# A hybrid trunk with expert retrieval on one core: conditioning on four column groups, norm and recurrence in steps, units packed into places by load

### Which function is being tuned?

```python
def run_trunk(x, c, ...):                                   # one layer
    mod = jax.nn.silu(c) @ w_ada + b_ada                    # (9 rows) x 1024 x 6144: "ada"
    sh1, sc1, g1, sh2, sc2, g2 = jnp.split(mod, 6, axis=-1)
    h = modulate(rmsnorm(x, norm1), sh1, sc1)
    u, xb, yb, gate_logits = split(h @ w_in)                # 1024 x 5120
    pooled = trailing_means(u) - u                          # "pool"
    y_a = (grouped(pooled, pool_mix) * pool_scale) @ w_branch_a      # "mix", "ba"
    xc = causal_conv(xb)                                    # "conv"
    r, i = sigmoid(xc @ w_rg + b_rg), sigmoid(xc @ w_ig + b_ig)      # "rgig"
    log_a = -8 * r * softplus(-lru_lambda); a = exp(log_a)
    bx = sqrt(-expm1(2 * log_a)) * i * xc                   # "rates"
    hs = scan(h = a * h + bx)                               # "lru"
    y_b = (hs * gelu(yb)) @ w_branch_b                      # "bb"
    g_a, g_b = split(sigmoid(gate_logits + b_gate))         # "mg"
    x = x + g1 * ((g_a * y_a + g_b * y_b) @ w_out)          # "out"
    h = modulate(rmsnorm(x, norm2), sh2, sc2)
    # PEER: 8 heads; queries h @ w_q, scores against 2 x 128 keys, top 16 of each, top 16 of 256 sums
    act = gelu(einsum('nd,nhkd->nhk', h, expert_u[idx])); wts = softmax(best) * act
    x = x + g2 * einsum('nhk,nhkd->nd', wts, expert_v[idx])
    return rmsnorm(x, final_norm)
```

### Which lines change?

It does four things. The conditioning product writes four column groups of the array (32 output rows each, two of the eight row blocks summed in each), so that each group holds a partial sum; a matmul with the matrix `fold` adds the four where the transpose was, and the bias is one row of the group buffer. Only ten conditioning blocks stay ahead of group 0's trunk; the fourteen others follow one by one behind every third unit of it. The norm is cut into the units norm, scale and shift, and the recurrence into rates and lru; sigmoid is written as tanh of half the argument, with the factors 1/2 moved into other operations. Group 1's units go to places by a table of loads of three engines and by the units that they depend on, instead of evenly.

```diff
+def norm_units(g, which):
+    return [(kind, g, which) for kind in ("norm", "scale", "shift")]
 def mixer_units(g):
     if g == 0:
+        for c in range(8):
+            units += [("xb", g, c), ("conv", g, c)]
         units += [("yb", g, 0), ("yb", g, 1)] + [("rgig", g, q) for q in range(4)]
         for q in range(4):
-            units += [("yb", g, c) for c in range(2 + 2 * q, 4 + 2 * q) if c < 8] + [("lru", g, q)]
+            units += [("rates", g, q)] + [("yb", g, c) for c in range(2 + 2 * q, 4 + 2 * q) if c < 8] + [("lru", g, q)]
...
-        for q in range(4):
-            units += [("conv", g, 2 * q), ("conv", g, 2 * q + 1), ("yb", g, q)]
-        units += [("rgig", g, 0), ("rgig", g, 1), ("lru", g, 0), ("rgig", g, 2), ("lru", g, 1), ("mg", g, 0), ("mg", g, 1),
-                  ("rgig", g, 3), ("lru", g, 2), ("mg", g, 2), ("mg", g, 3), ("lru", g, 3)]
+        units += [("xb", g, c) for c in range(8)] + [("u", g, c) for c in range(6)] + [("yb", g, c) for c in range(4, 8)]
+        units += [("conv", g, c) for c in range(3)] + [("yb", g, 0)] + [("conv", g, c) for c in range(3, 6)] + [("yb", g, 1)]
+        units += [("conv", g, c) for c in range(6, 8)]
+        units += [("rgig", g, 0), ("rgig", g, 1), ("rates", g, 0), ("yb", g, 2), ("yb", g, 3), ("lru", g, 0), ("rates", g, 1),
+                  ("rgig", g, 2), ("rgig", g, 3), ("u", g, 6), ("lru", g, 1), ("rates", g, 2), ("u", g, 7), ("lru", g, 2),
+                  ("rates", g, 3), ("mg", g, 0), ("mg", g, 1), ("lru", g, 3), ("mg", g, 2), ("mg", g, 3)]
...
+RATE, DEBT, SAVED = (5.6, 3.2, 4.6), (1.0, 3.0, 5.0), (5.6, 4.0, 4.6)
+def pack(units, places, first):
+    at = {unit: n for n, place in enumerate(places) for unit in place}
+    n, left = first, list(RATE)
     for unit in units:
-        place = max(place, first + int(before * (last - first) / total))
-        if sum(len(products_of(u)) for u in places[place] + [unit]) > NBANK:
-            place += 1
+        earliest = max([n] + [at[u] + gap for u, gap in before(unit) if u in at])
+        while True:
+            fits = all(not c or left[e] - sum(LOADS[u[0]][e] for u in places[n]) >= c - DEBT[e] for e, c in enumerate(LOADS[unit[0]]))
+            banks = sum(len(products_of(u)) for u in places[n] + [unit])
+            if n >= earliest and fits and banks <= NBANK:
+                break
+            left = [RATE[e] + min(SAVED[e], left[e] - sum(LOADS[u[0]][e] for u in places[n])) for e in range(3)]
+            n += 1
...
 def schedule():
-    start = [[("ada", 0, i)] for i in range(8)] + [[("modT", 0, 0)], [("ada", 0, 8), square], [norm], [("ada", 0, 9)]]
-    start += [[("ada", 0, i)] for i in range(10, 20)] + [[("modT", 0, 1)]] + [[u] for u in inputs + mixer_units(0)]
-    start += [[("ada", 0, 20)], [("ada", 0, 21)], [("tok", 0, 0)]]
+    start = [[("ada", 0, i)] for i in range(8)] + [[("modT", 0, 0), ("square", 0, 0)], [norm], [("ada", 0, 8)], [scale], [("ada", 0, 9)], [shift]]
+    later = [("ada", 0, i) for i in range(10, 24)]
+    for n, unit in enumerate(mixer_units(0)):
+        start.append([unit])
+        if n % 3 == 2 and later:
+            start.append([later.pop(0)])
+            if later and later[0][2] == 20:
+                start.append([("modT", 0, 1)])
+    start += [[("tok", 0, 0)]]
...
-    early = queries[8:] + [("tok", 1, 0), square, norm] + copied
-    spread(early, places, 0, COPY_PLACES)
+    lay([("tok", 1, 0)] + queries[8:], places, 0, 0, 1, 1, 2, 3, 4, 5, 5)
+    lay([("square", 1, 0)] + norm_units(1, 0), places, 4, 6, 7, 8)
...
+    pack(units[:conv], places, 9)
+    pack(units[conv:], places, 24)
-    spread(mixer_units(1) + tail, places, COPY_PLACES, DENSE_PLACES)
-    spread([("ada", 0, 22), ("ada", 0, 23)], places, 20, 30)
-    spread(queries[8:], places, PAIR0[2], PAIR0[2] + 16)
+    pack(queries[:4] + choice, places, places.index(next(p for p in places if ("shift", 1, 1) in p)) + 1)
+    ready = next(n for n, p in enumerate(places) if choice[0] in p)
+    pack([("tok", 2, 0), ("tok", 3, 0), ("tok", 4, 0)], places, ready - 2)
+    pack(queries[4:], places, ready + 1)
...
             def ada(i):                                     # TensorE
-                for k in range(KT):
-                    ins = nc.tensor.matmul(bank[0:NR, 0:WB], silu_c[:, k, :], w[:, k, :], start=k == 0, stop=k == KT - 1)
+                for half in range(2):
+                    for q in range(4):
+                        k = 2 * q + half
+                        ins = nc.tensor.matmul(bank[32 * q:32 * q + 32, 0:WB], silu_c[:, k, :], w[:, k, :], start=half == 0, stop=half == 1,
+                                               tile_position=(0, 32 * q))
...
-                    ins = nc.tensor.transpose(bank[:, (j - first) * NR:(j - first + 1) * NR], mod_rows[:, j * P:(j + 1) * P], ident[0:NR, 0:NR])
+                    rows = mod_rows(j // 2)[:, j % 2 * P:(j % 2 + 1) * P]
+                    ins = nc.tensor.matmul(bank[:, (j - first) * NR:(j - first + 1) * NR], rows, fold[:, :], start=True, stop=True)
...
             def lru_gates(g, q):                            # ScalarE
-                        nc.scalar.activation(cols(dst, g)[:, c, :], bank[:, 0:n], ACT.Sigmoid, bias=vec(bias)[:, c:c + 1]).then_inc(taken["rgig"], 1)
+                        nc.scalar.activation(cols(dst, g)[:, c, :], bank[:, 0:n], ACT.Tanh, scale=0.5, bias=vec(bias)[:, c:c + 1]).then_inc(taken["rgig"], 1)
-            def lru(g, q):
+            def rates(g, q):
...
             def ada(i):                                     # VectorE
-                V.tensor_tensor(dst, bank[0:NR, 0:WB], bias, ALU.add).then_inc(taken["ada"], 1)
+                rows = mod_rows(i)
+                V.tensor_tensor(rows, rows, bank[:, 0:WB], ALU.add).then_inc(taken["ada"], 1)
```

More of the change, by code:

```diff
@@ L118, in mixer_units @@
         units += [("mg", g, c) for c in range(8)]
+        units += [("mix", g, q) for q in range(4)]
     else:
-        for q in range(4):
-            units += [("conv", g, 2 * q), ("conv", g, 2 * q + 1), ("yb", g, q)]
-        units += [("rgig", g, 0), ("rgig", g, 1), ("lru", g, 0), ("rgig", g, 2), ("lru", g, 1), ("mg", g, 0), ("mg", g, 1),
-                  ("rgig", g, 3), ("lru", g, 2), ("mg", g, 2), ("mg", g, 3), ("lru", g, 3)]
+        units += [("xb", g, c) for c in range(8)] + [("u", g, c) for c in range(6)] + [("yb", g, c) for c in range(4, 8)]
[4 more added lines that the diff above has]
+                  ("rates", g, 3), ("mg", g, 0), ("mg", g, 1), ("lru", g, 3), ("mg", g, 2), ("mg", g, 3)]
         for q in range(4):
             units += [("mg", g, 4 + q), ("pool", g, q)]
-    units += [("mix", g, q) for q in range(4)] + [("mg", g, c) for c in range(8, 16)]
+        units += [("mix", g, q) for q in range(4)]
+    units += [("mg", g, c) for c in range(8, 16)]
     units += [(k, g, c) for k in ("ba", "bb") for c in range(8)]
@@ L129, in mixer_units @@
         units += [("out", g, c), ("square", g, 1 + c)]
-    return units + [("norm", g, 1)]
+    return units + norm_units(g, 1)
 def query_units(g):
@@ L140, in choice_units @@
     return [(kind, t, y) for kind in ("keytop", "keyrest", "pairtop", "pairrest", "number", "index")]
[L143 to L151, removed]
-    for unit in units:
-        place = max(place, first + int(before * (last - first) / total))
-        if sum(len(products_of(u)) for u in places[place] + [unit]) > NBANK:
-            place += 1
-        places[place].append(unit)
-        before += max(weight_of(unit), 0.01)
+LOADS = {"xb": (5.4, 0, 0.5), "u": (5.4, 0, 0.5), "yb": (5.4, 0, 0.5), "conv": (0, 1.9, 0), "rgig": (2.7, 0, 2.1), "rates": (0, 0.8, 7.0),
+         "lru": (0, 5.3, 0), "mg": (5.4, 0, 0.5), "pool": (0, 3.0, 0), "mix": (2.7, 0, 1.0), "ba": (5.4, 0.5, 0), "bb": (5.4, 1.0, 0),
+         "out": (5.4, 0.5, 0), "square": (0, 0, 0.5), "norm": (5.4, 0.6, 1.8), "scale": (0, 6.2, 0), "shift": (0, 0, 4.9), "tok": (2.2, 0, 2.4),
+         "q": (5.4, 0, 0.5), "ada": (3.4, 0.4, 0), "keytop": (1.0, 3.7, 0), "keyrest": (0, 2.6, 0), "pairtop": (0, 2.3, 0),
+         "pairrest": (0, 2.9, 0), "number": (0, 2.6, 1.5), "index": (0, 4.3, 0)}
@@ new lines, with before @@
+RATE, DEBT, SAVED = (5.6, 3.2, 4.6), (1.0, 3.0, 5.0), (5.6, 4.0, 4.6)
+def before(unit):
+    kind, g, b = unit
+    return {"conv": [(("xb", g, b), 1)], "rgig": [(("conv", g, 2 * b + 1), 2)], "rates": [(("rgig", g, b), 1)],
+            "lru": [(("rates", g, b), 1), (("yb", g, 2 * b + 1), 1)], "mg": [(("lru", g, b // 2) if b < 8 else ("pool", g, 3), 1)],
+            "pool": [(("lru", g, 3), 1)], "mix": [(("pool", g, 3), 1)],
+            "ba": [(("mg", g, 15), 1), (("mix", g, 3), 2)], "out": [(("bb", g, 7), 1)], "norm": [(("square", g, 8 * b), 1)],
+            "scale": [(("norm", g, b), 1)], "shift": [(("scale", g, b), 1)], "xb": [(("shift", g, 0), 1)],
+            "q": [(("shift", g, 1), 1)], "keytop": [(("q", int(g > 1), 4 * b + 3), 1)]}.get(kind, [])
@@ new lines, in pack @@
+def pack(units, places, first):
```

(124 more changed lines are left out.)

41 lines of the change are left out of this document (17 added, 24 removed).

### What did one profiled run look like?

The page is one execution under the profiler, slowest core; times in us unless marked ns, Lnnn a source line. Parts: engine busy times, 40 slices in busy tenths (PEclk is TensorE's granted clock), DMA queues, the critical chain, the costliest instruction groups (busy, mean ns, idle before and its releaser), DMA issues.

```text
span 2100.7 us, 17171 instructions
## 1 busy us (share of the span) xinstructions
PE 1760.5 (84%) x5376; PEld 910.3 (43%) x5376; DVE 1320.2 (63%) x2949; ACT 1109.9 (53%) x2109; POOL 757.6 (36%) x582
## 2 busy tenths in 40 slices
PE   8999986599977799997979877877777778877776
PEld 3699974244433355554535322232322323323222
DVE  2352248687794876775775676667666667666544
ACT  1062023444347674234456566667666666666665
POOL 0000003144331234343334445544445454554663
PEclk9999999799998899999989999999999999999999
DMA  8756559599985699997999999999999999999996
GB/s 279 257 202 208 203 195 361 191 394 390 408 315 184 228 367 383 392 361 273 385 356 360 394 410 420 411 409 405 406 400 420 403 401 397 399 421 406 402 422 284
DMA packets 104659, 730.12 MB, mean 348 GB/s; under 512 B 12956, under 2 KB 13350, under 8 KB 16879
## 3 DMA queue, kind: packets, MB, share of 16 engines
q0 software_dynamic: 82976, 604.02, 71.9%
q1 hardware_dynamic: 20196, 122.34, 16.0%
q10 hardware_dynamic: 1396, 2.67, 0.4%
HBM read 725.92 MB, written 3.06 MB: 347 GB/s over the span
## 4 chain that ended last, share of the span: by engine, by line
PE 45%; DMA 27%; DVE 16%; ACT 8%; issue 2%; POOL 1%; DVEq 0%; SPq 0%; POOLq 0%; ACTq 0%
PE bank L570 23%; DMA t_uv_rows<-in_expert_uv,t_arena 22%; DVE t_uv_rows L1227 6%; PE v_sum L654 6%; PE v_sum L655 5%; PE bank L526 4%; ACT t_uv_rows L823 4%; DMA t_uv_rows<-in_expert_uv,t_idx 3%; PE v_sum L649 3%; PE v_sum L650 2%; DVE t_uv_rows L1235 2%; ACT t_wts L817 1%; PE bank L547 1%; POOL t_uv_rows L484 1%; DVE t_arena L1012 1%
## 5 line engine op out<-in xcount | busy, mean ns | idle before, releaser
L1227 DVE CUSTOM_DVE_ANT_0 t_uv_rows<-t_uv_rows,t_arena 128x1024 f32<-128x1024 f32 x384 | 468.9, 1226 | 354.6 <-DMA t_uv_rows<-in_expert_uv,t_arena 350.2
L484 POOL DMA_INDIRECT t_uv_rows<-in_expert_uv,t_arena x384 | 502.7, 1309 | 511.4 <-PE v_sum L650 320.3
L570 PE MATMUL bank<-t_arena,t_weights 128*128 128x192 f32 (+1 forms) x2560 | 648.7, 412 | 18.2 <-ACT t_arena L719 10.5
L823 ACT ACTIVATE t_uv_rows<-t_uv_rows,t_wts 128x1024 f32<-128x1024 f32 x480 | 551.2, 1148 | 15.7
L570 PEld LDWEIGHTS bank<-t_arena,t_weights 128*128 128x128 f32 x2560 | 456.5, 193 | 216.8 <-issue 68.1
L484 POOL DMA_INDIRECT t_uv_rows<-in_expert_uv,t_idx x192 | 253.8, 1322 | 806.4 <-DVEq L1212 307.6
L815 ACT ACTIVATE t_gelus<-t_dots 128x1 f32<-128x1 f32 x576 | 114.5, 199 | 638.3 <-DVE t_dots L1227 636.8
L654 PE MATMUL v_sum<-t_uv_rows,t_ident 128*128 128x512 f32 (+1 forms) x576 | 319.3, 637 | 117.8 <-DVE t_uv_rows L1235 66.0
L649 PE MATMUL v_sum<-t_uv_rows,t_ident 128*128 128x512 f32 x384 | 218.9, 653 | 151.1 <-ACT t_uv_rows L823 150.7
L655 PE MATMUL v_sum<-t_uv_rows,t_ident 128*128 128x512 f32 (+1 forms) x576 | 302.8, 608 | 0.0
L1227 DVE CUSTOM_DVE_ANT_0 t_uv_rows<-t_uv_rows,t_tok 128x1024 f32<-128x1024 f32 x192 | 230.6, 1221 | 69.2 <-DMA t_uv_rows<-in_expert_uv,t_idx 69.1
(11 more groups left out here) (194 smaller groups left out, 1024.7 us busy)
## 6 DMA issues: line engine op xcount, KB each, us to landing
t_weights<-in_w_in SPq DMA_DIRECT2D x40, 1024.0 KB, 5.4
t_weights<-in_w_ada SPq DMA_DIRECT2D x24, 1024.0 KB, 5.1
t_weights<-in_w_q SPq DMA_DIRECT2D x16, 1024.0 KB, 6.2
t_weights<-in_w_branch_a SPq DMA_DIRECT2D x8, 1024.0 KB, 7.7
t_weights<-in_w_branch_b SPq DMA_DIRECT2D x8, 1024.0 KB, 6.3
t_weights<-in_w_out SPq DMA_DIRECT2D x8, 1024.0 KB, 6.9
t_uv_rows<-in_expert_uv,t_arena POOLq DMA_INDIRECT x384, 9.6
t_weights<-in_keys_t SPq DMA_DIRECT2D x20, 256.0 KB, 7.4
```

The source lines that it names most:

```text
L484: pool.indirect_dma_start(out=row(r), out_offset=None, in_=A["expert_uv"], in_offset=bass.IndirectOffsetOnAxis(ap=idx_of(t)[:, n:n + 1], a ...
L570: ins = nc.tensor.matmul(bank[:, 0:n], w[:, k, j * P:(j + 1) * P], src[:, k, :], start=k == 0, stop=k == KT - 1)
L823: nc.scalar.activation(v, v, ACT.Copy, scale=wts[:, col(r)]).then_inc(scaled_done, 1)
L1227: V.tensor_tensor_reduce(out=u, in0=u, in1=h2_rows(t), scale=1.0, scalar=0.0, op0=ALU.mult, op1=ALU.add, accum_out=dots[:, col(r)]).then_i ...
```

### How long did it take before?

| | before |
|---|---|
| median of 3 runs | 2101.09 us (2098.1 to 2106.15) |
| the profiled execution: its time, its span | 2102.55 us, 2100.7 us |
| TensorE matmul busy (PE) | 1760.5 us, 84% |
| VectorE busy (DVE) | 1320.2 us, 63% |
| ScalarE busy (ACT) | 1109.9 us, 53% |
| GpSimd busy (POOL; issues the gathers) | 757.6 us, 36% |
| moved by DMA | 730.12 MB, 348 GB/s over the span; gathers 604.02 MB |
| chain that ended last | PE 45%, DMA 27%, DVE 16%, ACT 8% |

### Faster or slower?

The edit hardly moved the run time (-0.49%).

The changed kernel takes 2092.4 us (median of 7 runs) against 2103.18 us (2098.1 to 2112.57) for the kernel before in the same runs: a ratio of 0.9951 with a 95% interval of 0.993 to 0.9973, about 10 us less, where 2036 us were forecast.

The account below looks back on a forecast made before the run. TensorE was taken to bound the kernel to about 310 us, to run with holes to about 1060, then gathers to fill the DMA engines. 2101 - 23 (start) - 35 - 7 (group 1) = 2036 us, range 1990 to 2080.

Parts of the forecast that it names:

- a start: Until pair 0 starts, about 310 us: trunk start minus 39, later blocks plus 15, blocks 20 and 21 minus 7, filler plus 8.
- run 42 us shorter: Not a run number: forecast for group 1's trunk and first 96 pairs, 35 us of waits recovered and 7 from blocks leaving.
- an unchanged gather stage: From about 1060 us to the end: expert gathers fill the DMA engines (share 1.00, 408 GB/s) and the byte count stays.
- group 1's stretch: From about 310 to 1060 us: about a third to a half of TensorE's waits recovered, 35 us; blocks leaving, minus 7.
- the fourteen conditioning blocks between the trunk's units: In group 0's trunk: the later blocks return to TensorE's path at about 1.1 us each, plus 15 us.
- a filler more or less: Group 0's second norm loses blocks 20 and 21 as a filler, plus 8 us; their leaving the old place gives minus 7.
- The start of the trunk: Group 0's trunk begins near 48 us instead of 87, minus 39: first eight blocks about 31 us, stepped norm some 13.
- the worth of the column groups: In conditioning: a block costs about 0.9 us instead of 3.64; the first eight, limited by loads, take about 31 us.
- The fewer table loads: In group 1's stretch: with recurrence steps apart and places filled by load, they recover 35 us of TensorE's waits.
- The named way to lose: In the first 96 pairs: late pair sums and choices lose 30 us of gather time, giving about 2115 us; slower 0.06.

### Why the prediction missed

The forecast was 2036 us (1990 to 2080); the change took 2092.4 us. The forecast had three parts: a start, up to the first gather of expert rows, 23 us shorter; the stretch in which the trunk of the second group of tokens (group 1) and the first 96 pairs of gathers run 42 us shorter; and an unchanged gather stage. The start was the miss. It came out 18.8 us longer (first gather at 328.4 us instead of 309.6), and this is the main cause of the small gain. That the kernel became faster at all is owed to group 1's stretch; the start, a gain of 23 us in the forecast, had the wrong sign.

- **The step that failed: the fourteen conditioning blocks between the trunk's units were to cost their own 1.1 us each, 15 us in all, and a filler more or less.** Each needs a load of 1 MB, and the sum has no wait for it. From the trunk's start to the first gather the kernel before takes 222.3 us and the changed one 276.3, 54 us more where 16 were forecast. Nearly all lies between 52 and 163 us: the conditioning matmuls 15.3 us (as forecast), the second turning of the modulation 8.3 us, TensorE idle for 17.6 us, and trunk matmuls that took 65.5 us for 320 instructions instead of the 53.4 us that the kernel before's rate gives (85.6 us for 513). The waits, the slower matmuls and the turning are not in the forecast. The rows that these come from, of the kernel before (87 to 183 us):

```profile
L570 PE MATMUL bank<-t_arena,t_weights 128*128 128x192 f32 x513 | 85.6, 330 | 0.0
```

  and of the kernel after (52 to 163 us):

```profile
L620 PE MATMUL bank<-t_arena,t_weights 128*128 128x192 f32 x320 | 65.5, 370 | 17.3 <-DMA t_weights<-in_w_in 11.3 <-ACT t_arena L771 6.1
L574 PE MATMUL bank<-t_weights,t_silu_c 128*32 128x256 f32 x224 | 15.3, 396 | 5.5 <-DMA t_weights<-in_w_ada 5.5
L586 PE MATMUL bank<-t_fold,t_arena 128*128 128x9 f32 x48 | 8.3, 318 | 0.6 <-DVE t_arena L993 0.6
```

- **The main cause: the order of the blocks let the three-slot ring of weights run dry.** A load may start when the block three places earlier is done, and lands about 5 us later. "Behind every third unit" counts units that load nothing, such as the convolutions, so a conditioning block with 1.04 us of work came after only one or two trunk products (2.8 to 5.5 us) at first, and between the two halves of a trunk block. With the same fourteen blocks put behind every second complete weight block instead, TensorE was busy for 110.27 of the same 111 us, the first gather came 23 us earlier (305.2 us), and the kernel took 2071.3 us, a ratio of 0.9842 (0.9802 to 0.9881) to the kernel before. That is 23 of the 42 us by which the start missed. The other 19 us (305.2 us against the 286.6 us that the forecast implies) are mostly the next point and the 4 to 5 us by which the trunk starts late; the rest is not apportioned.
- **A term put at nothing: the turning by `fold`.** Adding the four groups' partial sums takes a matmul with `fold` where the kernel before has transposes. Of the kernel before, and then of the kernel after:

```profile
39.55 1.13 PE bank L536 x16
...
85.71 1.62 PE bank L536 x24
```

```profile
32.02 6.98 PE bank L586 x32
...
129.46 8.35 PE bank L586 x48
```

  That is 15.3 us in place of 2.75, and the clock falls with it. In the run with the better order, where TensorE waited for no load between 52 us and the turning, the granted clock was 1.00 ahead of the second turning and 0.63 in it, with TensorE busy for 8.87 of 9.5 us; the 64 trunk instructions behind it took 12.12 us instead of 10.60. The last two rows of the next point show it. No run settles why the clock falls there.
- **The lower clock was in part a consequence of the waits.** Ahead of the second turning, from 52 to 128 us, the granted clock was 0.88 in the changed kernel and 0.96 in the run without the waits, though both had nearly the same clock up to 52 us (0.71 and 0.66 from 25 to 52 us). The Trainium skill's page TensorE: Matmul & The Clock Gate, section HAM oscillation — how this bites in real kernels, describes a kernel whose compute is shorter than its wait for the next load and which so falls back to the lower clock each time. This trace agrees that such waits cost clock: 0.88 with them, 0.96 without. Of the 12.1 us of slower trunk matmuls some 8 us stand behind waits for loads (an estimate: 2.3 us are in the first products, slow in both kernels, and 2 us are behind the turning). The rows, of the changed kernel and then of the run without the waits:

```profile
52.00:128.00 76.00, 62.13 (x406) 53.68 (x410) 32.33 (x115) 24.18 (x55) 0.00 (x0) 0.88 0.58 223
```

```profile
52.00:128.00 76.00, 75.27 (x501) 70.44 (x502) 46.90 (x158) 38.81 (x88) 0.00 (x0) 0.96 0.66 241
128.00:170.00 42.00, 42.00 (x289) 39.35 (x291) 8.78 (x23) 9.67 (x22) 0.00 (x0) 1.00 0.75 274
171.00:180.50 9.50, 8.87 (x52) 8.88 (x50) 0.42 (x1) 0.00 (x1) 0.00 (x0) 0.63 0.58 220
```

- **The start of the trunk was forecast well, the worth of the column groups less so.** The trunk came at 52 us for a forecast 48 (before: 87), with the first eight blocks done at 31.4 us (forecast 31, before 39). The 4 us are accounted for by the first turning, 7.0 us where 16 transposes took 1.13 us, and by products at a clock of 0.71. A block did drop from 3.64 to 1.04 us of TensorE. The Trainium skill's page TensorE: Matmul & The Clock Gate, section Measured speedup vs the span model, gives 3.07 for four row tiles and 2.38 for three column tiles, of other sizes than here. The four column groups here ran 3.4 times faster (3.57 us on the whole array against 1.04). But putting the blocks back on the whole array cost only 22 us of the 61 that 24 such differences make: on the groups, TensorE waited 33.8 us for weights up to 330 us, on the whole array 15.0 us, and the turning took 15.3 us against 10.5. And with the start's order as before and the rest as changed, the twenty blocks ahead of the trunk were done 10 us earlier (75.4 us for 85.1), but the turning behind them took 10.4 us instead of 1.6, so the trunk started at 86.4 us. That run took 2071.2 us (ratio 0.9843), as little as the one with the better order (2071.3 us): at its start nothing is won or lost, and its gain is group 1's.
- **Group 1's stretch: right in direction, 10 us short.** It went from 751.0 to 719.1 us, -31.9 for a forecast -42. With the places and the order of group 1's units as before, and all else changed, it was 747.4 us, and the kernel took 2120.3 us (ratio 1.0085), so the packing with that order earned 28 us of it. The fewer table loads (113 to 84), which the forecast counted among the reasons, were worth no more than the remaining 3.6 us in that run, together with the split units and the two conditioning blocks taken out; what they are worth under the new places alone, no run shows. TensorE's waits for the norms (34.5 us before) fell away, those for the pair combination did not shrink: the row of the changed kernel, 320 to 1060 us, against 58.0 us before, is

```profile
PE v_sum L704 <- DVE t_uv_rows L1298: 69.9, 17, 15.5
```

- **The gather stage was unchanged, as forecast**: 1040.1 us before, 1041.6 after, DMA share 1.00 in both. What the first two stages gave or took did reach the end: +18.8 - 31.9 + 1.5 makes the -11.6 us of the span.
- **The named way to lose did not happen.** The packer was to crowd the early places and delay the gathers of the first 96 pairs. The last of them was issued 13 us earlier than before. The forecast's price for it, about 2115 us, does not follow from its own terms either: 30 us lost and 23 gained at the start give 2108.

### What carries over to other kernels?

A faster matmul shortens only what the array bounds: before pricing a block by its TensorE time, price its load through the ring, from the moment its slot comes free to its landing. Price also what puts the split sums together again: here 15.3 us in place of 2.75. When short blocks are threaded between long ones, count the blocks that share the ring, not the units in the list, and leave enough work between two short ones to cover a landing: here two blocks (10.6 us) covered 5 us, and one or two products (2.8 to 5.5 us) did not. An order that costs waits can cost the clock as well, so the loss is larger than the idle time that the profile shows (17.6 us idle, and by the estimate above some 8 us of slower matmuls).

### What did the hardware show that was not expected?

Turning the modulation by a matmul with a nine-column `fold` takes 8.3 us for 48 instructions, where 24 transpose instructions from nine partitions took 1.62 us. Its weight loads (PEld) fill that time: each has 128 x 128 elements and takes 273 ns, against 136 ns for the nine-partition loads of the transposes. Of the kernel after (52 to 163 us), and then of the kernel before (80 to 90 us):

```profile
L586 PEld LDWEIGHTS bank<-t_fold,t_arena 128*128 128x128 f32 x48 | 8.3, 273 | 1.1 <-DVE t_arena L993 1.1
```

```profile
L536 PEld LDWEIGHTS bank<-t_ident,t_arena 9*128 9x128 f32 x24 | 1.6, 136 | 1.1 <-DVE t_arena L938 1.1
```

And the DMA engines could be nearly half idle (share 0.57, 219 GB/s from 52 to 163 us) while TensorE waited for weights: with three slots the loads of 1 MB came in bursts of up to 428 GB/s with empty slices between them.
